# Attention half of the last output projection issued first, with new order tables for the end

## The edit

A new stage `ha` runs the four attention slices of both banks of a tile, and leaves the sums open (`stop=False`). Where a tile was opened so, its `oa` and `ob` run only the four slices of MTC, and the waits for the transposed attention and for the banks stand at `ha`. The new table of PE opens the first two tiles of the last window so. All five tables of the last two periods are new.

```diff
--- before.py
+++ after.py
@@ -80,31 +80,31 @@
 
 
 PE_LAST = """
-    gc0-1@7 gc1-1@6 sc00@2 gc2-1@5 gc3-1@4 sc01@2 sc02@0 sc10@6 cv0@5 cv1@2 sc11@0 pv00@6 cv2@3
-    sb0@4 sc12@0 cv3@5 sb1 sc20@0 pv01@2 pv10@6 sc21@2 sc22@6 sb2 pv11@5 sc30@2 sc31@0 sb3 tr0@6
-    oa0@2 oa1@0 ob0 ob1 oa2@2 pv20@4 sc32@6 ob2 pv21@0 lnm@4 lnr@5 oa3@2 tr1@7 tr2@7 ob3 pv30@6
-    oa0+1@0 pv31@3 oa1+1@4 ob0+1 ob1+1 tr3@7 oa2+1@2 oa3+1@6 ob2+1 ob3+1
+    gc0-1@7 gc1-1@6 sc00@0 sc01@2 gc2-1@5 gc3-1@4 sc02@0 sc10@6 cv0@5 cv1@4 cv2@6 pv00@3 sc11@0
+    sc12@4 cv3@7 sc20@0 sb0@4 sb1 pv01@2 pv10@6 pv11@5 sc21@2 sc22@6 sb2 sb3 sc30@2 sc31@0 sc32@6
+    oa0@2 oa1@0 ob0 ob1 oa2@6 tr0@4 pv20@2 ob2 lnm@0 pv21@1 lnr@5 pv30@6 oa3@2 tr1@7 ob3 ha0+1@4
+    pv31@7 tr2@3 ha1+1@2 oa0+1 ob0+1 oa1+1 tr3@7 ob1+1 oa2+1@4 oa3+1@2 ob2+1 ob3+1
 """
 ACT_LAST = """
-    ex00 gct0-1 gct1-1 gct2-1 gct3-1 ex01 ex02 ya0 ex10 yb0 ex11 ya1 yb1 ya2 ex12 yb2 ya3 ex20 yb3
-    ex21 ex22 ex30 ex31 oq0 mt0 ex32 oq1 oq2 mt1 ta0 ta1 ta2 ta3 mt2 oq3 oq0+1 mt3 oq1+1 oq2+1 oq3+1
+    gct0-1 ex00 gct1-1 gct2-1 ex01 gct3-1 ex02 ex10 ya0 yb0 ya1 yb1 ya2 ex11 ex12 ya3 yb2 ex20 yb3
+    ex21 ex22 ex30 ex31 ex32 mt0 oq0 oq1 ta0 ta1 oq2 ta2 ta3 mt1 mt2 oq3 oq0+1 mt3 oq1+1 oq2+1 oq3+1
 """
 DVE_LAST = """
-    gcd0-1 gcd1-1 gcd2-1 gcd3-1 mu00 mu01 mu02 pd00 mu10 mu11 mu12 pd01 pd10 mu20 va mu21 mu22 vb
-    mu30 vc pd11 od0 vd od1 pd20 mu31 od2 td0 td1 pd21 td2 y0 y1 td3 od3 y2 y3 mu32 of0 of1 pd30 of2
-    pd31 of3 od0+1 od1+1 of0+1 of1+1 od2+1 od3+1 of2+1 of3+1
+    gcd0-1 gcd1-1 gcd2-1 gcd3-1 mu00 mu01 mu02 mu10 mu11 pd00 mu12 pd01 pd10 va mu20 mu21 mu22 vb
+    pd11 mu30 vc mu31 od0 mu32 vd od1 pd20 od2 td0 pd21 td1 td2 y0 y1 td3 od3 y2 y3 of0 pd30 of1
+    pd31 od0+1 of2 od1+1 of3 of0+1 od2+1 of1+1 od3+1 of2+1 of3+1
 """
 POOL_LAST = """
-    yp0 yp1 yp2 ma00 ma01 yp3 op0 ma10 ma11 op1 ma20 ma21 op2 z0 z1 z2 z3 op3 ma30 ma31 op0+1 op1+1
+    yp0 yp1 ma00 yp2 yp3 ma01 ma10 op0 ma11 ma20 ma21 op1 z0 z1 z2 z3 op2 ma30 ma31 op3 op0+1 op1+1
     op2+1 op3+1
 """
 SP_LAST = """
-    xl0 xl1 xl2 xl3 xl0+1 xl1+1 st0 st1 st2 xl2+1 st3 xl3+1 st0+1 st1+1 st2+1 st3+1
+    xl0 xl1 xl2 xl3 xl0+1 xl1+1 st0 st1 xl2+1 st2 xl3+1 st3 st0+1 st1+1 st2+1 st3+1
 """
 
 WINDOW_STAGES = ("sc", "ex", "mu", "pv", "pd", "ma", "tr", "mt", "cv", "ya", "yb", "yp", "sb", "lnr", "lnm",
                  "td", "ta", "y", "z")
-OUT_STAGES = ("oa", "ob", "od", "oq", "op", "of", "st", "xl")
+OUT_STAGES = ("ha", "oa", "ob", "od", "oq", "op", "of", "st", "xl")
 HALO_STAGES = ("rb", "xn", "k", "ke", "v", "ve", "gl", "gv", "gt", "gu")
 UNIT_STAGES = ("xs", "q", "qe", "ga", "gat", "gad", "gc", "gct", "gcd", "R")
 PREP_STAGES = ("ldt", "sq", "ss")
@@ -155,8 +155,8 @@
     for kind, x, ix, b in pe:
         if b is None:
             continue
-        span = (b, b + 1) if kind in ("oa", "sc") else (b,)
-        use[kind, x, ix] = (b, filled[b], sorted(set(room[y] for y in span if room[y])))
+        span = (b, b + 1) if kind in ("ha", "oa", "sc") else (b,)
+        use["oa" if kind == "ha" else kind, x, ix] = (b, filled[b], sorted(set(room[y] for y in span if room[y])))
         filled[b] += 1
         for y in span:
             room[y] = (b, filled[b])
@@ -189,6 +189,7 @@
     sp_walk = walk(SP_FIRST, SP_ORDER, SP_LAST, n_win)
     pool_walk = walk(POOL_FIRST, POOL_ORDER, POOL_LAST, n_win)
     use = bank_uses(pe_walk)
+    opened = set(s[0:3] for s in pe_walk if s[0] == "ha")
     per_seg = 8
 
 
@@ -562,16 +563,28 @@
                 elif kind == "lnm":
                     t.wait_ge(s_newton, root_upto(x))
                     spread_rows(stage, RMX[:, 256:384])
+                elif kind == "ha":
+                    i = ix[0]
+                    b = use["oa", x, ix][0]
+                    released(t, ("tr", x, ix))
+                    room(("oa", x, ix))
+                    for half in range(2):
+                        for kc in range(4):
+                            t.matmul(PS[b + half], lhsT=MTA[:, kc, i * 128:(i + 1) * 128],
+                                     rhs=Wo[:, kc, half * 512:half * 512 + 512], start=(kc == 0), stop=False)
                 elif kind in ("oa", "ob"):
                     i = ix[0]
                     half = 0 if kind == "oa" else 1
                     b = use["oa", x, ix][0]
+                    halved = ("ha", x, ix) in opened
                     if half == 0:
-                        released(t, ("tr", x, ix))
+                        if not halved:
+                            released(t, ("tr", x, ix))
                         if i == 0:
                             t.wait_ge(s_mtc, 4 * (x + 1))
-                        room(stage)
-                    for kc in range(KC):
+                        if not halved:
+                            room(stage)
+                    for kc in range(4 if halved else 0, KC):
                         MT = MTA if kc < 4 else MTC
                         m = t.matmul(PS[b + half], lhsT=MT[:, kc % 4, i * 128:(i + 1) * 128],
                                      rhs=Wo[:, kc, half * 512:half * 512 + 512], start=(kc == 0), stop=(kc == KC - 1))
```

## What the kernel has to compute

```python
h = rms_norm(x, norm_g)
q, k, v, g_attn, u_conv, g_conv = split(h @ w_in)
attn = windowed_gqa(q, k, v, sink)      # |t - s| <= 128, ALiBi, sink logit
conv = conformer_conv(u_conv, ...)      # GLU, depthwise conv (31), LayerNorm, SiLU
mix  = concat([attn * silu(g_attn), conv * silu(g_conv)])   # 512 + 512 channels
y    = rms_norm(x + mix @ w_out, final_g)
```

## Baseline

| | before |
|---|---|
| time, median of 3 runs | 1214.01 us (1213.55 to 1215.83) |
| time of the profiled execution | 1214.56 us |
| its span, slowest core (core 4) | 1212.9 us |
| spans of the eight cores | 1204.6 to 1212.9 us |
| granted PE clock, mean | 0.990 to 0.991 |
| busy: PE, DVE, ACT, POOL | 95%, 71%, 57%, 23% |
| PE busy in 1160 to 1170 us, granted clock | 9.67 us, 0.99 |
| PE busy in 1170 to 1180 us, granted clock | 6.84 us, 0.86 |
| PE busy in 1180 to 1190 us, granted clock | 4.40 us, 0.67 |
| PE busy in 1190 to 1200 us, granted clock | 10.00 us, 0.95 |

### Its profile

The page is one execution under the profiler, slowest core; times in us unless marked ns, Lnnn a source line. Parts: engine busy times, 40 slices in busy tenths (PEclk is TensorE's granted clock), DMA queues, the critical chain, the costliest instruction groups (busy, mean ns, idle before and its releaser), DMA issues.

```text
span 1212.9 us, 28756 instructions; the slowest of 8 cores (1204.6 to 1212.9 us)
## 1 busy us (share of the span) xinstructions
PE 1146.9 (95%) x9548; PEld 552.4 (46%) x9548; DVE 856.6 (71%) x1610; ACT 688.9 (57%) x1029; POOL 277.9 (23%) x410
## 2 busy tenths in 40 slices
PE   2899999999999999999999999999999999999975
PEld 1544444444444444444444444444444444444432
DVE  4544857769586776858677695867769586776776
ACT  3436554757465475646547564654756465474752
POOL 4101211322212132221213222121322212132224
PEclk9899999999999999999999999999999999999988
DMA  9982325243343523334352333435243343503504
GB/s 214 204 148 89 92 105 144 106 130 84 139 110 129 155 105 124 90 140 109 135 149 105 128 86 140 109 130 154 105 128 86 140 109 129 155 36 117 163 5 174
DMA packets 61488, 148.61 MB, mean 123 GB/s; under 512 B 7456, under 2 KB 40480, under 8 KB 59168
## 3 DMA queue, kind: packets, MB, share of 16 engines
q1 hardware_dynamic: 58752, 138.75, 37.4%
q0 software_dynamic: 2016, 7.87, 4.0%
q10 hardware_dynamic: 576, 0.15, 0.1%
HBM read 85.66 MB, written 33.55 MB: 98 GB/s over the span
## 4 chain that ended last, share of the span: by engine, by line
PE 71%; DVE 10%; issue 7%; DMA 7%; ACT 3%; POOL 1%; DVEq 0%; ACTq 0%; POOLq 0%; SPq 0%
PE ps L431 16%; PE ps L442 15%; PE ps L576 14%; PE ps L543 8%; PE ps L493 7%; DMA sb_XT<-xT 4%; PE ps L512 4%; PE ps L523 3%; DMA sb_Wp<-w_in 2%; PE ps L484 2%; DVE sb_XTOK L955 1%; DVE sb_XN L802 1%; PE ps L532 1%; ACT sb_PT L680 1%; ACT sb_TH L730 1%
## 5 line engine op out<-in xcount | busy, mean ns | idle before, releaser
L431 PE MATMUL ps<-sb_XN,sb_Wp 128*128 128x512 bf16 x1152 | 269.0, 379 | 1.3 <-issue 0.2
L442 PE MATMUL ps<-sb_XN,sb_Wp 128*128 128x512 bf16 (+1 forms) x1024 | 231.0, 374 | 1.9 <-ACT sb_TH L664 1.3
L680 ACT ACTIVATE sb_PT<-ps 128x1024 bf16<-128x1024 f32 x188 | 191.7, 1021 | 70.7 <-PE ps L512 70.3
L431 PEld LDWEIGHTS ps<-sb_XN,sb_Wp 128*128 128x128 bf16 x1152 | 106.0, 98 | 133.2 <-issue 19.6
L1024 POOL TENSOR_TENSOR sb_MA<-sb_TO,sb_SGA 128x256 bf16<-128x256 f32 x128 | 91.8, 717 | 298.4 <-DVE sb_TO L861 296.1
L847 DVE TENSOR_TENSOR sb_PT<-sb_PT,sb_ET 128x1024 bf16<-128x1024 bf16 x192 | 141.9, 766 | 24.9 <-ACT sb_PT L680 24.9
L730 ACT ACTIVATE sb_TH<-sb_XTOK 128x1024 bf16<-128x1024 f32 x60 | 63.3, 1054 | 169.4 <-DVE sb_XTOK L955 135.3
L962 DVE SCALAR_TENSOR_TENSOR sb_XTOK<-sb_XTOK,sb_SS,sb_fgb 128x1024 f32<-128x1024 f32 x60 | 90.6, 1511 | 80.9 <-POOL sb_SS L1033 80.9
L442 PEld LDWEIGHTS ps<-sb_XN,sb_Wp 128*128 128x128 bf16 x1024 | 95.4, 98 | 111.8 <-issue 9.9
L576 PE MATMUL ps<-sb_Wo,sb_MTA 128*128 128x512 bf16 x512 | 133.8, 384 | 1.7 <-DVE sb_XT L955 0.7
L576 PE MATMUL ps<-sb_Wo,sb_MTC 128*128 128x512 bf16 x512 | 132.7, 382 | 0.0
(11 more groups left out here) (99 smaller groups left out, 1445.8 us busy)
## 6 DMA issues: line engine op xcount, KB each, us to landing
sb_R<-sb_HB SPq DMA_DIRECT2D x256, 135.0 KB, 3.3
sb_XT<-xT SPq DMA_DIRECT2D x15, 2048.0 KB, 9.0
sb_XTOK<-xtok SPq DMA_DIRECT2D x60, 512.0 KB, 3.4
y<-sb_XTOK SPq DMA_DIRECT2D x60, 512.0 KB, 2.7
sb_Wp<-w_in POOLq DMA_DIRECT2D x9, 512.0 KB, 27.8
sb_XT<-xT SPq DMA_DIRECT2D x4, 512.0 KB, 9.2
sb_R<-xT SPq DMA_DIRECT2D x1, 2048.0 KB, 17.2
sb_Wo<-w_out POOLq DMA_DIRECT2D x4, 512.0 KB, 28.9
```

Of the source, the lines that this page charges most:

```text
L431: m = t.matmul(P, lhsT=weight(kc, c0, 128), rhs=xn_of(stage[1], kc, x0, 512), start=(kc == 0), stop=(kc == KC - 1))
L442: m = t.matmul(out, lhsT=weight(kc, c0, 128), rhs=x, start=(kc == 0), stop=(kc == KC - 1))
L680: a.activation(out=PT[:, i % 2, kb, :, :], in_=PSA[:, b:b + 2, :], func=AF.Exp, scale=0.125, bias=kbias[:, kcol:kcol + 1] if edge else 0.0 ...
```

## Expected

The prediction took TensorE, not full in the last 30 us and waiting for late MTC, to set the end. The terms 0.5 + 3.5 + 0.4 - 1.2 gave some 3.2 us saved, so 1210.5 us, range 1207.3 to 1214.0.

## Timing with the edit

The edit saved 0.5% of the run time.

| | before | after |
|---|---|---|
| time, median | 1213.78 us (4 runs) | 1208.79 us |
| ratio to before, 95% interval | | 0.995 (0.9931 to 0.997) |
| span of the profiled execution, slowest core | 1212.9 us (core 4) | 1207.8 us (core 2) |
| last period, median of 8 cores | 76.1 us | 71.3 us |
| in it: last MTC written, us into the period | 50.3 | 49.5 |

The "last period" is counted on each core from its first `gc` matmul of the last table to the end of its span. That takes out the part ahead of the change, whose length differs by up to 10 us between the cores of one run. It shortened by 4.8 us (75.7 to 76.8 us on the eight cores before, 70.1 to 71.6 after), and the median time of the kernel by 5.0 us.

A forecast was written before the change was run, and what follows sets the result against it.

The forecast's parts named there:

- The end is set by TensorE, MTC and what lies behind it, and the 9 us behind the last addition's start stay: Last 30 us: TensorE isn't full, its last projection needs late MTC; the tail from last addition to end stays 9 us.
- MTC 0.5 us earlier: Last window: the last MTC product should come only about 0.5 us earlier than 1187.3, with two mask products ahead on VectorE.
- 16 matmuls fewer behind MTC are 3.5 us, and one group of attention products 0.4: Last projection on TensorE: 48 matmuls instead of 64 behind MTC save 3.5 us, one product group 0.4 us more.
- 1.2 us given back by the wait for the last tile's transpose: Last tile: `tr3` waits for last mask and gate products until about 1191, giving back 1 to 1.5 us; 1.2 summed.
- The clock: TensorE's last projection: if the clock recovers sooner, the gain is 5 us instead of some 3.2 us.
- The strongest other way: VectorE becomes the limit, extra mask products delay the layer-norm root, MTC comes 2 us later; kernel 1215 us; slower: 0.06.

## Review

### Why the prediction was right, and where it was mis-sized

The forecast was 1210.5 us (1207.3 to 1214.0) with "faster" at 0.62. The kernel took 1208.79 us against 1213.78, ratio 0.995 (0.9931 to 0.997).

**The main cause.** In the last period (counted on each core from the first matmul that the last tables issue) TensorE waits for the four MTC slices and then has the whole last projection before it. The openings (the new stage `ha`) put 16 of its 64 matmuls ahead of that point. From the last MTC to the last matmul's end it took 16.6 us before and 12.3 us after. That is 4.3 us of a last period that became 4.8 us shorter; MTC itself came 0.8 us earlier. (These are medians of the eight cores, and don't add up exactly.) It works only together with the new order of the other stages. The new tables without the openings gave a ratio of 0.9992, the openings in the old tables 0.9998, both together 0.995. With both, and only VectorE's last divisions and additions put back behind the scalings, it was 1.0005.

Point by point:

- *The end is set by TensorE, MTC and what lies behind it, and the 9 us behind the last addition's start stay.* Right in the main. The time from TensorE's end to the end of the span stayed at 9.1 us; the one from the last addition's start went from 9.0 to 8.4 us, as that addition started later behind TensorE's end.
- *MTC 0.5 us earlier.* It was 0.8 (50.3 to 49.5 us into the period). The layer norm's root did end later, 32.9 us into the period in the median instead of 31.7 to 32.5, as the prediction's other way had it; but MTC's first slice no longer waited for a projection that stood behind a transpose, and began some 2.4 us sooner.
- *16 matmuls fewer behind MTC are 3.5 us, and one group of attention products 0.4.* Right, nearly. In a kernel that ran the openings and then computed both tiles whole again, so that they saved nothing, MTC to TensorE's end took 14.3 to 14.8 us on the cores whose second opening ran at full clock and 16.0 on the others; in the changed kernel the same two kinds of cores took 11.5 to 11.7 and 12.9. The matmuls gave 3.1 to 3.2 us. The product group is 0.37 us from its start to the next matmul's (core 4 before).
- *1.2 us given back by the wait for the last tile's transpose.* This term of the sum failed: the transpose followed the matmul ahead of it at once on six cores, after 0.12 us on the slowest and after 0.44 on one. The second opening ended only after MTC, and with the 12 matmuls behind it kept TensorE busy until the gate product was ready. The wait I had feared is there in two kernels with another order: 1.46 us with the openings in the old tables, and 0.5 to 2.3 us with the divisions late.
- *The clock.* The prediction named it only as an upside ("if the clock recovers sooner, 5") and kept it out of the sum of 3.2 us. It was the second term that was mis-sized. With no opening at all, MTC to TensorE's end took 16.7 us in the median (15.9 to 17.4). With the openings run and both tiles then computed whole again it took 14.7 us on six cores and 16.0 on two, so the clock gave 2.0 us where it was full again by MTC and 0.7 where it wasn't. Before, TensorE idled 5.2 us, and the eight matmuls behind MTC took 3.3 us (1187.65 to 1190.97 on core 4) where they take 1.7 at full clock. After, the slow matmuls were on the slowest core those of the first opening (8 in 3.53 us), which nothing waited for; on four other cores they were those of the second opening (2.9 to 3.3 us) and some behind it, and these cores took 12.9 us behind MTC instead of 11.5 to 11.7. The page "TensorE: Matmul & The Clock Gate" of the Trainium skill, section "HAM oscillation — how this bites in real kernels", describes matmul bursts that each start at the low clock again after a wait for data. The traces agree for the long waits: behind the 5.2 us before, and behind 5.7 us with no opening, the group of attention products took 0.82 us on all eight cores, where it takes 0.53 at full clock. Behind the shorter wait of 2.65 us ahead of the first opening they go both ways: five cores of the changed kernel ran its 8 matmuls at full clock (1.89 us), three took 2.6 to 3.5.
- *The strongest other way* (VectorE becomes the limit, 1215 us) didn't happen, but it lay closer than its chance of 0.06 says. The kernel in which only seven VectorE stages stood in another order took 1214.53 us, as the last tile's transpose waited for its division and gate, and the third tile 2.30 us for banks that a late addition had to clear.

What the prediction didn't see is that the openings alone would bring nothing. With the openings in the old tables MTC to TensorE's end took 15.2 us instead of 12.3, and MTC was written 1.4 us later than in the changed kernel. The order of the new tables was priced as 0.5 us of earlier MTC and 0.4 us of a product group moved away; what it does beyond that is to keep three other chains off TensorE's path once MTC is no longer followed by 64 matmuls: the last tile's mask, division and gate; the additions that clear banks; and the load of the last residuals. The last was seen when old tables had the openings and the mask early: TensorE's work behind MTC fell to 13.3 us, and the time from its end to the span's end grew from 9.1 to 11.0 us, since the residual's load stood behind a store. There, too, MTC was written late (1.7 us later than in the changed kernel), which is as much of the loss as the load. Which share of the gain belongs to the earlier MTC and to each of the three chains in the changed kernel wasn't separated.

### What to carry to other kernels

An accumulation with an early and a late operand can be opened with the early one, in PSUM banks that are free by then (here the first opening still waited 2.65 us for its bank). It can give twice: less work behind the late operand, and a TensorE that is at full clock when that operand arrives, which here was so on four of eight cores. Look first at what comes next to the path (bank clearing, the last tile's inputs, loads queued behind stores): here each half of the change alone was measured at less than 0.1%, not clear of zero, and the two together at 0.5%. To read such small effects, count from an anchor at the start of the changed part, core by core.

### What the runs showed of the hardware

The same program has cores with and without a low clock at the critical point, in one and the same execution. In the changed kernel, four cores took 11.5 to 11.7 us from MTC to the end of TensorE's work, and four 12.9. The twelve matmuls behind MTC that take 2.75 us on core 2 took 3.33 on core 4, and the second opening ahead of them 3.04 instead of 1.89. The two openings are linked: in the changed kernel and in the one that computes both tiles again, all 8 cores whose first opening ran slower than at full clock (2.6 to 3.5 us) had the second at full clock, and of the 8 whose first ran at full clock 6 had the second slow. Why a core falls on one side or the other is open.

VectorE and GpSimd slow each other. While GpSimd wrote MTC before the change, a mask product took 1.64 us and in calmer stretches 0.68. A scaling took 2.18 us beside it (after, core 2) and 1.28 with GpSimd idle. GpSimd's own MTC products, the same instruction each time, took from 1.16 to 2.13 us after. The page "GPSIMD Engine Reference" of the Trainium skill, section "Key points", says that GpSimd shares its SBUF interfaces with VectorE and contends with instructions that have two SBUF inputs; both of these have two, and the trace agrees.
